# Later conditioning multiplied during the values' stage, its rows summed in one PSUM bank, and spread by one float32r product each

## The chip, the cores and the metric

The kernel runs on one core of one Trainium2 chip. The metric is the device time of one execution in microseconds (us), lower is better; each number of a set of runs is their median.

## What is computed

The reference is a transformer layer (retention, a convolution branch, a gated merge, a hierarchical mixture of 32 experts) followed by two mixer layers. For this change only the conditioning of the first layer matters: a vector `c` of 1024 numbers goes through silu and is multiplied by `w_ada` (1024 x 6144), and the 6144 results are six vectors that shift, scale and gate the tokens.

```python
s_lat = jax.nn.silu(c)
mod_lat = s_lat @ p['w_ada'] + p['b_ada']
sh_m, sc_m, gt_m, sh_f, sc_f, gt_f = jnp.split(mod_lat[:, None, :], 6, axis=-1)
u_lat = _modulate(h_lat, sh_m, sc_m)
...
mix = _merge_branches(o, g, glu, gates, p)
h_lat = _layernorm(ALPHA * h_lat + gt_m * mix, p['ln1_g'], p['ln1_b'])
moe = _hier_moe(_modulate(h_lat, sh_f, sc_f), p)
h_lat = _layernorm(ALPHA * h_lat + gt_f * moe, p['ln2_g'], p['ln2_b'])
```

The first two vectors (`sh_m`, `sc_m`) are needed before anything else. The last four (4096 columns, called `tail` in the kernel) are needed only after the mixing product; they are "the later conditioning".

## The kernel before, in words

**Data and stages.** There are 256 tokens, as two tiles of 128 (`NT`). Weights come from HBM in *units* of 512 rows by 512 columns (1 MB), through a ring of `RING2` = 4 slots. The stages run in this order: glu (8 units), keys k (4 units), values v (8), queries q (4), g (8), gate (8), then the output stage: `ret` (8 units), `conv` (4) and `mix` (4), with the 16 units of `tail` among them, then router and 32 experts, then the two mixer layers. Key and value units are multiplied for both the tokens (`lat`) and the context (`ctx`), so a key or value unit is 48 products, any other unit 24.

**One weight unit's way.** SyncE issues the load of unit n once unit n-4 is done (`unit`, L590 to L595: it waits for `unit_done` >= n-3). A unit of float32 weights is used as a sum of two float32r parts: ScalarE copies the leading part into one of two buffers (`lead`, L2557, `leading_part`, L2547, recorded at L2550; it waits for the load and for the unit two places earlier to be done), VectorE makes the remainder (`own_remainder`, L1534), and TensorE multiplies (`gemm_unit`, L800; `both_unit`, L987, for keys and values). The 16 tail units skip this: they are used straight from the ring in float32. The order of loads is the order of the list `units` (L233 to L259), and each engine's instructions are written out by hand in the order in which they run.

**PSUM.** Eight banks are used as four pairs. `take` and `take_next` (L318, L336) write a plan: which pair each result uses, and as which of its users. `claim(key)` on TensorE (L788) waits until all earlier users of the pair were emptied; `evacuate` and `freed` on the emptying engine count that. In the values' stage the plan goes round: `v_lat0` in pair 0, `v_ctx0` in 1, `kT1` in 2, `v_lat1` in 3, `v_ctx1` in 0, and so on (L356).

**ScalarE in the values' stage** (L2666 to L2693), a pattern that repeats for each tile t; `both_v(t)` empties `v_lat` t and `v_ctx` t:

```python
lead("v", 2, 0)
lead("v", 2, 1)
both_v(1)
context_state(0)
decay_keys(2)
decay_keys(3)
```

**TensorE in the values' stage** (L1042 to L1046): `both_tile("v", 0)`, a turn of roped keys, then for t = 1 to 3 `both_tile("v", t)` and `context_state(t - 1)`.

**The later conditioning, before.** A tail block t is 512 columns, two units. `tail_unit` (L1118, products at L910 in `row_products`) multiplies the 32-column stationary `s_cols` (16 copies of silu(c), 16 of silu(c_ctx)) by the four 128-row parts of a unit, each into its own quarter of 32 partitions; `product_rows` (L2566) has ScalarE copy the result to SBUF; `spread_tail` (L923) makes two products into the second bank: the bias (float32r, L927) and `pick` times those rows (float32, L928), which adds the four quarters and spreads the sum over all 128 partitions. `spread` (L2776) has ScalarE copy that to where VectorE uses it. Blocks 0 to 5 and spreads 0 to 5 stand before the end of the mixing product, blocks 6 and 7 and spreads 6 and 7 after it, the last unit between the two router products `route(0)` and `route(1)` (L1197 to L1202).

**SyncE's queue around the change.** One queue carries all loads, in program order, and a wait in it holds everything behind it. After the load of `(glu, 2, 1)` it issues six small loads (L692 to L697: `c_rows`, `c_rope1`, the router's weights and biases); the next is the weight unit `(glu, 3, 0)`. The experts' weights (2 MB each) have nine places; `(0, gate)`, `(0, up)` and `(2, down)` go out during the gate and output stages, the others in `first_experts` (L700), after the mixing product, the last tail units and `mod_spread` 8.

**VectorE around the change.** `modulate(1, 0)`, `u_rest(1, 0)`, then `gated(0)` (L1605 to L1656), which needs the glu results; later `lo_of` (the remainders) among many `conv_taps`; `rope_q(0)` at L1740.

## Time and profile before

| | |
|---|---|
| Median of 3 runs | 1558.88 us (1558.36 to 1559.94) |
| The profiled execution: its own time is given as the span | 1555.3 us |
| Busy in that span | TensorE 1482.4 us (95%), VectorE 708.1 (46%), ScalarE 573.0 (37%), GpSimd 411.2 (26%) |
| Moved by DMA | 381.18 MB, mean 245 GB/s |
| Chain that ended last | TensorE 77%, DMA 10%, VectorE 4%, ScalarE 3% |

The span runs from the first instruction of the profiled execution to its last; the runs' times include what lies around it, 3.6 us between the span and the median. The share of busy time is a mean over stages with different limits, so each stage has to be read by itself. In the rows, PE is TensorE's products, PEld its weight loads, ACT ScalarE, DVE VectorE, SPq SyncE's queue. A float32 product is recorded as two matmuls (x8 for the four products of a tail unit), a float32r product as one.

### The profile page before, as it was taken

How to read it: one execution, taken by the hardware profiler on the slowest of the kernel's cores; microseconds unless marked ns; L12 is line 12 of the kernel's file. 1: busy time of each engine (PE TensorE's matmuls, PEld its weight loads, DVE VectorE, ACT ScalarE, POOL GpSimd, SP SyncE). 2: the span in 40 equal slices, each digit the busy share in tenths (PEclk: the TensorE clock that was granted, in tenths of full speed). 3: DMA queues.
4: the chain of work that ended last, by engine and by line, in shares of the span. 5: the costliest groups of instructions: out<-in, count | busy, mean ns of one | idle time of the engine just before them, and what ended most of it. 6: DMA issues, size and time to landing. Idle time of an engine off the chain costs nothing.

```text
span 1555.3 us, 22931 instructions
## 1 busy us (share of the span) xinstructions
PE 1482.4 (95%) x9454; PEld 1027.3 (66%) x9454; DVE 708.1 (46%) x1292; ACT 573.0 (37%) x778; POOL 411.2 (26%) x314
## 2 busy tenths in 40 slices
PE   5999999999999899999999999799999899999998
PEld 3787888888767543444443443378888678878786
DVE  2469988575545831211212111326423634333674
ACT  2431424454343311222221221334445355364554
POOL 0000000010000100000000000259878785857564
PEclk9999999999999999999999999999999999999999
DMA  9732224326689999999999999656456343434432
GB/s 321 242 117 82 82 82 156 124 97 240 245 304 331 344 410 427 426 426 428 428 427 427 427 430 426 247 181 230 156 171 216 134 162 109 151 120 136 136 109 95
DMA packets 108738, 381.18 MB, mean 245 GB/s; under 512 B 7782, under 2 KB 9614, under 8 KB 94958
## 3 DMA queue, kind: packets, MB, share of 16 engines
q1 hardware_dynamic: 108654, 380.02, 64.8%
q8 instruction: 58, 0.95, 0.3%
q14 instruction: 26, 0.21, 0.0%
HBM read 378.95 MB, written 1.05 MB: 244 GB/s over the span
## 4 chain that ended last, share of the span: by engine, by line
PE 77%; DMA 10%; DVE 4%; ACT 3%; POOL 1%; issue 1%; SPq 0%; DVEq 0%; ACTq 0%; POOLq 0%
PE ps L812 12%; PE ps L813 12%; PE ps L821 12%; PE ps L1234 11%; DMA arena<-in_w_exp_up 9%; PE ps L1244 5%; PE ps L1005 3%; PE ps L1004 3%; PE ps L1011 3%; PE ps L1255 2%; PE ps L895 2%; PE ps L1265 1%; PE ps L1401 1%; POOL w_lo L2469 1%; DMA ring<-in_w_ret_out 1%
## 5 line engine op out<-in xcount | busy, mean ns | idle before, releaser
L2469 POOL TENSOR_TENSOR w_lo<-ring,w_hi 128x512 fp32r<-128x512 f32 x280 | 375.0, 1376 | 128.0 <-ACT w_hi L2550 116.3
L2550 ACT ACTIVATE w_hi<-ring 128x2048 fp32r<-128x2048 f32 x130 | 246.8, 1912 | 292.8 <-PE ps L821 130.2
L812 PE MATMUL ps<-w_hi,xt_hi 128*128 128x512 f32 x512 | 202.0, 395 | 0.0
L813 PE MATMUL ps<-w_hi,xt_lo 128*128 128x512 f32 x480 | 187.0, 390 | 0.0
L1538 DVE TENSOR_TENSOR w_lo<-ring,w_hi 128x2048 fp32r<-128x2048 f32 x60 | 138.0, 2302 | 68.9 <-ACT w_hi L2550 68.5
L1234 PE MATMUL ps<-arena 128*32 128x512 f32 x1408 | 155.3, 593 | 7.1 <-DMA arena<-in_w_exp_up 6.1
L812 PE MATMUL ps<-w_hi,yt_hi 128*128 128x512 f32 x352 | 138.6, 394 | 2.8 <-ACT w_hi L2550 2.4
L2469 POOL TENSOR_TENSOR w_lo<-ring,w_hi_ahead 128x512 fp32r<-128x512 f32 x8 | 9.9, 1270 | 475.0 <-ACT w_hi_ahead L2874 472.3
L821 PE MATMUL ps<-w_lo,xt_hi 128*128 128x512 f32 x512 | 126.7, 390 | 1.7 <-POOL w_lo L2469 1.7
L1234 PEld LDWEIGHTS ps<-arena 128*32 128x32 f32 x1408 | 48.5, 110 | 110.9 <-issue 109.7
L2132 DVE TENSOR_SCALAR selT<-ps 128x256 fp32r<-128x256 f32 x32 | 13.6, 425 | 232.5 <-ACT arena L2889 232.5
L2887 ACT ACTIVATE arena<-ps 128x512 f32<-128x512 f32 x32 | 34.6, 1082 | 211.2 <-PE ps L1234 211.2
L812 PEld LDWEIGHTS ps<-w_hi,xt_hi 128*128 128x128 f32 x512 | 96.1, 188 | 24.5 <-issue 4.8
L821 PEld LDWEIGHTS ps<-w_lo,xt_hi 128*128 128x128 f32 x512 | 96.0, 188 | 22.1 <-POOL w_lo L2469 2.1
L813 PEld LDWEIGHTS ps<-w_hi,xt_lo 128*128 128x128 f32 x480 | 90.2, 188 | 18.2
L2476 POOL TENSOR_SCALAR arena<-arena 128x4 f32<-128x4 f32 x4 | 8.6, 2153 | 351.4 <-DVE arena L1778 351.4
L1632 DVE SCALAR_TENSOR_TENSOR arena<-arena 128x256 f32<-128x256 f32 x240 | 96.6, 478 | 0.0
L813 PE MATMUL ps<-w_hi,ut_lo_lat 128*128 128x512 f32 x224 | 87.4, 390 | 0.0
L821 PE MATMUL ps<-w_lo,yt_hi 128*128 128x512 f32 x352 | 87.1, 389 | 0.0
L812 PEld LDWEIGHTS ps<-w_hi,yt_hi 128*128 128x128 f32 x352 | 66.1, 188 | 22.8 <-issue 6.2
L2125 DVE SCALAR_TENSOR_TENSOR ye_lo<-ps,arena,ye_hi 128x512 fp32r<-128x512 f32 x31 | 23.3, 751 | 122.3 <-ACT ye_hi L2882 122.3
L1244 PE MATMUL ps<-arena 128*32 128x512 f32 x672 | 76.5, 595 | 1.1 <-DVE arena L2134 1.1
(327 smaller groups left out, 2348.3 us busy)
## 6 DMA issues: line engine op xcount, KB each, us to landing
arena<-in_w_exp_gate SPq DMA_DIRECT2D x22, 2048.0 KB, 24.1
arena<-in_w_exp_up SPq DMA_DIRECT2D x22, 2048.0 KB, 28.6
arena<-in_w_exp_down SPq DMA_DIRECT2D x21, 2048.0 KB, 27.8
ring<-in_w_in SPq DMA_DIRECT2D x40, 1024.0 KB, 5.1
ring<-in_b_w_in SPq DMA_DIRECT2D x40, 1024.0 KB, 5.1
ring<-in_a_w_in SPq DMA_DIRECT2D x24, 1024.0 KB, 5.2
ring<-in_w_exp_down SPq DMA_DIRECT2D x11, 2048.0 KB, 26.7
ring<-in_w_exp_gate SPq DMA_DIRECT2D x10, 2048.0 KB, 24.2
```

The source lines that it names most:

```text
L812: pe.matmul(o[:, tt, :], hi[:, k, x_], w[:, c, :], start=(bias is None and j == 0 and c == 0), stop=False)
L813: pe.matmul(o[:, tt, :], lo[:, k, x_], w[:, c, :], start=False, stop=False)
L821: mm = pe.matmul(o[:, tt, :], hi[:, (UC * j + c + at) % (UC * nk), x_], w_lo2[:, slots_of[n], c, :], start=False, stop=(j == nk - 1 and c ...
L1004: pe.matmul(o[:, tt, :], yt_hi[:, 8 * s + k, x_], w[:, c, :], start=False, stop=False)
L1005: pe.matmul(o[:, tt, :], ut_lo[s][:, k, x_], w[:, c, :], start=False, stop=False)
L1011: mm = pe.matmul(o[:, tt, :], yt_hi[:, 8 * s + UC * j + c, x_], w_lo2[:, slots_of[n], c, :], start=False, stop=(j == 1 and c == UC - 1))
L1234: mm = pe.matmul(ps[SLOTS * i + 32 * q:SLOTS * i + 32 * (q + 1), 0, :], x_, places[m, GATE + i][:, k, :], start=(k == 0), stop=(k == KC - 1))
L1244: mm = pe.matmul(ps[SLOTS * half + 32 * q:SLOTS * half + 32 * (q + 1), 3, :], hT[:, r, 32 * q:32 * (q + 1)], down_rows(m, r, half), start= ...
L1538: dve.tensor_tensor(w_lo2[:, slots_of[n]], ring[:, slots_of[n]], w[:, :, :].bitcast(F32), ALU.subtract).then_inc(S("w_lo_vector"), 1)
L1632: ins = dve.scalar_tensor_tensor(conv[:, k, :], z, cwT[:, k, j:j + 1], conv[:, k, :], ALU.mult, ALU.add)
L2469: ins = pool.tensor_tensor(w_lo2[:, slots_of[n], k, :], ring[:, slots_of[n], k, :], w[:, k, :].bitcast(F32), ALU.subtract)
L2550: act.activation(part_of(n)[1][:, :, :], ring[:, slots_of[n]], ACT.Copy).then_inc(S("w_hi_full"), 1)
```

## The change

Six things change together.

1. **Order of the units.** The 16 tail units move from the output stage to the values' stage: after each of the eight value units come two tail units, on TensorE and in SyncE's list of loads. The blocks after unit `(v, t, j)` are the two units of block 2t + j.
2. **Form of the products.** All 64 products of the later conditioning add up in one PSUM bank, `tail_rows`, in pair 3. The stationary operand is a window of 32 columns on `s_window`, where columns 7 and 15 hold silu(c) and the others zero; the window of block t starts at column 7 - t, so block t lands in rows t and 8 + t of each quarter and adds zero to the others.
3. **PSUM plan.** `tail_rows` holds pair 3 from the first block to `split_tail`, so the values' stage has three pairs: `v_lat` t always in 0, `v_ctx` t always in 1, `kT1` and the states in 2. The first q tile takes pair 0.
4. **Bias and spread.** SyncE loads the bias twice into `tail_sum`, which VectorE has cleared; SyncE waits for that clearing after the load of `(glu, 2, 1)`, ahead of the six small loads. `split_tail` (VectorE, before `rope_q(0)`) adds the rows and the bias and splits the sum into two float32r parts. A spread is then one float32r product, in the output stage. ScalarE's eight copies of product rows, the second load of `pick` and the second `conditioning` go.
5. **After the mixing product.** No blocks and no spreads are left there; 56 filling products (`stay_busy`) stand before the first turn of `h`. `(2, gate)` is loaded when the second mix unit is done, ahead of `(0, down)` and `(2, up)`.
6. **Memory.** The DMA scratch shrinks from 16384 to 256 bytes, and the arena grows by what is freed.

ScalarE's order in the values' stage is not touched. The diff, cut to its core:

```diff
+        stream("k", w_in, KCOLS, 2)
+        for t in range(4):
+            for j in range(2):
+                stream_unit("v", w_in, VCOLS[t], t, j)
+                for i in range(2):
+                    stream_unit("tail", w_ada, 4 + 2 * t + j, 2 * t + j, i)
...
-        take_next("v_lat0", "v_ctx0", ("kT", 1), "v_lat1", "v_ctx1", ("S", 0), "v_lat2", "v_ctx2", ("S", 1), "v_lat3", "v_ctx3", ("S", 2))
+        take("v_lat0", 0)
+        take("v_ctx0", 1)
+        take("tail_rows", 3)
+        take(("kT", 1), 2)
+        for t in range(1, 4):
+            take("v_lat%d" % t, 0)
+            take("v_ctx%d" % t, 1)
+            take(("S", t - 1), 2)
+        turns[0] = 4
...
                 if n == at_unit["gate", 2, 1]:
-                    sp.wait_ge(S("ret_exps"), H)
-                    sp.dma_start(pick[1], a["c_pick"]).then_inc(S("load_pick"), 16)
...
                 if n == at_unit["glu", 2, 1]:
+                    sp.wait_ge(S("bias_cleared"), 2)
+                    for part in range(2):
+                        sp.dma_start(tail_sum[8 * part:8 * (part + 1)], a["b_ada"][0:1, 2 * D:6 * D].rearrange("o (r c) -> (o r) c", c=W)).then_inc(S("load_bias"), 16)
+                    sp.dma_start(tail_cols, a["c_tail"]).then_inc(S("load_bias"), 16)
                     for name, v in (("c_rows", row_fb), ("c_rope1", rope1)):
...
             def first_experts():
+                sp.wait_ge(S("unit_done"), max(n for n in range(n_before) if slots_of[n] in (0, 1)) + 1)
+                expert_load(2, 2, GATE)
                 sp.wait_ge(S("unit_done"), end_of("mix", 1))
                 expert_load(0, 0, DOWN)
-                for part, slots in ((GATE, (0, 1)), (UP, (2, 3))):
-                    sp.wait_ge(S("unit_done"), max(n for n in range(n_before) if slots_of[n] in slots) + 1)
-                    expert_load(2, 2, part)
+                expert_load(2, 2, UP)
...
             def spread_tail(t):
-                pe.wait_ge(S("mod_rows"), 4 + t + 1)
-                o = buf(("tail", t))
-                pe.matmul(o[:, 1, :], hot[:, BIAS_ROWS["tail"] + t:BIAS_ROWS["tail"] + t + 1].broadcast_to([P, P]), bias_parts[:, :], start=True, stop=False)
-                pe.matmul(o[:, 1, :], pick[1][:, 0, :], mod_rows[1][:, t % 2, :], start=False, stop=True).then_inc(S("mod_spread"), 1)
+                pe.wait_ge(S("bias_ready"), 2)
+                o = claim(("tail", t))
+                pe.matmul(o[:, 1, :], tail_hot[:, t:t + 1].broadcast_to([P, P]), tail_parts[:, :], start=True, stop=True).then_inc(S("mod_spread"), 1)
...
+            def tail_unit(t, j):
+                n = at_unit["tail", t, j]
+                if (t, j) == (0, 0):
+                    claim("tail_rows")
+                    pe.wait_ge(S("s_ready"), 2)
+                o = buf("tail_rows")
+                pe.wait_ge(S("w_full%d" % slots_of[n]), 16 * fills[n])
+                for c in range(UC):
+                    quarter = slice(32 * c, 32 * (c + 1))
+                    mm = pe.matmul(o[quarter, 0, :], s_window[:, UC * j + c, 7 - t:39 - t], ring[:, slots_of[n], c, :],
+                                   start=(t == 0 and j == 0), stop=(t == 7 and j == 1))
+                mm.then_inc(S("unit_done"), 1)
+
+            def value_tile(t):
+                for j in range(2):
+                    both_unit("v", t, j)
+                    for i in range(2):
+                        tail_unit(2 * t + j, i)
+
+            value_tile(0)
             turn_roped("k_roped", 1, ("kT", 1))
             for t in range(1, 4):
-                both_tile("v", t)
+                value_tile(t)
                 context_state(t - 1)
...
             pe.wait_ge(S("load_router"), 64)
+            stay_busy(claim("router"), 56)
             turn_h(0)
             route(0)
-            tail_unit(7, 1)
             turn_h(1)
             route(1)
-            spread_tail(7)
             turn_logits()
...
+            dve.memset(tail_sum, 0.0).then_inc(S("bias_cleared"), 1)
+            link(dve.memset(s_window, 0.0))
+            settle()
+            link(dve.tensor_copy(s_window[:, :, 7:8], sT[:, 0:KC].unsqueeze(2)))
+            dve.tensor_copy(s_window[:, :, 15:16], sT[:, 0:KC].unsqueeze(2)).then_inc(S("s_ready"), 1)
             gated(0)
...
+            def split_tail():
+                dve.wait_ge(S("load_bias"), 192)
+                dve.wait_ge(S("bias_cleared"), 2)
+                dve.wait_ge(S("unit_done"), end_of("tail", 7))
+                link(dve.tensor_copy(tail_hot[:, :], tail_cols[:, 0:8]))
+                dve.scalar_tensor_tensor(tail_sum, buf("tail_rows")[:, 0, :], tail_cols[:, 10:11], tail_sum, ALU.add, ALU.add).then_inc(S("pair_free%d" % plan["tail_rows"][0]), 1)
+                pair_evacuated(dve, "tail_rows")
+                link(dve.tensor_copy(tail_lead[:, :], tail_sum))
+                link(dve.tensor_scalar(tail_low, tail_sum, tail_cols[:, 9:10], None, ALU.mult))
+                settle()
+                dve.scalar_tensor_tensor(tail_parts[:, :], tail_lead[:, :].bitcast(F32), tail_cols[:, 8:9], tail_low, ALU.mult, ALU.add).then_inc(S("bias_ready"), 1)
+
+            split_tail()
             rope_q(0)
```

## Rows read from the trace of the kernel before

**Rows 1.** The page, part 2: GB/s that the DMA engines moved, in 40 equal slices.

```profile
GB/s 321 242 117 82 82 82 156 124 97 240 245 304 331 344 410 427 426 426 428 428 427 427 427 430 426 247 181 230 156 171 216 134 162 109 151 120 136 136 109 95
```

**Rows 2.** Busy by stage: PE, PEld, DVE, ACT, POOL, granted clock, DMA share, GB/s.

```profile
137.00:161.00 24.00, 24.00 (x112) 19.85 (x111) 23.85 (x50) 5.71 (x5) 0.00 (x0) 1.00 0.27 89
...
400.00:460.00 60.00, 57.64 (x275) 39.28 (x273) 28.92 (x21) 24.19 (x19) 0.00 (x0) 1.00 0.82 294
...
570.00:600.00 30.00, 30.00 (x300) 12.42 (x300) 6.65 (x18) 5.69 (x12) 0.00 (x0) 1.00 1.01 427
```

**Rows 3.** Chain that ended last, output stage: start us, us, what.

```profile
404.91 1.00 PE ps L910 x8
405.90 0.43 PE ps L812
...
434.26 0.86 PE ps L928 x2
...
488.66 1.85 PE ps L910 x16
...
513.62 1.81 PE ps L821 x8
515.43 2.71 PE ps L910 x24
```

**Rows 4.** Timeline of ScalarE, values' stage: start us, us, instruction, idle before.

```profile
160.95 1.92 ACT L2550 ACTIVATE w_hi<-ring 128x2048 fp32r<-128x2048 f32 x1 [9.01 <-PE ps L1011]
162.78 2.83 ACT L2523 ACTIVATE arena<-ps 128x1024 f32<-128x1024 f32 x3
```

**Rows 5.** Timeline of TensorE, values' stage.

```profile
160.75 1.03 PE L895 MATMUL ps<-arena 128*128 128x128 f32 x8
...
184.45 3.62 PE L1034 MATMUL ps<-arena 128*128 128x256 f32 x16
```

**Rows 6.** Timeline of SyncE's queue, first and third of three loads in a row.

```profile
404.94 0.37 SPq L595 DMA_DIRECT2D ring<-in_w_ret_out  x1
...
405.96 0.41 SPq L595 DMA_DIRECT2D ring<-in_w_ada  x1
```

**Rows 7.** DMA issues from 404 to 406.5 us: KB each, us to landing.

```profile
ring<-in_w_ret_out SPq DMA_DIRECT2D x1, 1024.0 KB, 5.0
arena<-in_x SPq DMA_DIRECT2D x1, 1024.0 KB, 7.1
ring<-in_w_ada SPq DMA_DIRECT2D x1, 1024.0 KB, 9.2
```

**Rows 8.** Timeline of SyncE's queue, first stage.

```profile
47.06 0.51 SPq L693 DMA_DIRECT2D arena<-in_c_rows  x1
...
48.79 4.46 SPq L695 DMA_DIRECT2D arena<-in_w_router_exp  x1
...
57.06 69.61 SPq L595 DMA_DIRECT2D ring<-in_w_in  x9
```

**Rows 9.** Timeline of VectorE, first stage: the product that the new clearing precedes.

```profile
73.56 1.22 DVE L1612 TENSOR_TENSOR arena<-ps,arena 128x1024 f32<-128x1024 f32 x1
```

**Rows 10.** Timeline of TensorE, first stage: bias rows of the last glu tile.

```profile
76.62 0.71 PE L798 MATMUL ps<-bias_parts,hot 128*128 128x512 f32 x2
```

**Rows 11.** DMA issues from 57 to 58 us: KB each, us to landing.

```profile
ring<-in_w_in SPq DMA_DIRECT2D x1, 1024.0 KB, 5.8
```

**Rows 12.** Busy time and granted clock after a pause of TensorE, columns as in rows 2.

```profile
522.00:529.00 7.00, 5.89 (x32) 3.47 (x30) 6.46 (x10) 2.03 (x3) 2.12 (x1) 0.54 1.02 435
```

**Rows 13.** Chain that ended last, from the router to the first expert.

```profile
524.06 3.63 PE ps L1185 x16
...
532.11 1.94 PE ps L1185 x16
...
546.52 7.11 PE ps L1234 x64
```

**Rows 14.** Chain that ended last, end of the experts.

```profile
945.57 36.50 DMA arena<-in_w_exp_up
```

More of the change, by code:

```diff
@@ L40 @@
 RING = 6
-ARENA = 53200 - RING * UC * W
-FLAG_AT = 16512
+SCRATCH = 256
+FLAG_AT = SCRATCH + 128
 RING_AT = FLAG_AT + 32
 ARENA_AT = RING_AT + 4 * RING * UC * W
+ARENA = (229344 - ARENA_AT) // 4
+PLACE = KC * W
 HI = 3
@@ L198, in build @@
         o = o_sm
+        cwT = const(KC, 32)
         lg = const(2 * H)
@@ L250, in build @@
             stream_unit("glu", w_in, GLU[t], t, j)
-        for name in ("k", "v", "q", "g", "gate"):
+        w_ada = a["w_ada"][0]
+        stream("k", w_in, KCOLS, 2)
[4 more added lines that the diff above has]
+                    stream_unit("tail", w_ada, 4 + 2 * t + j, 2 * t + j, i)
+        for name in ("q", "g", "gate"):
             stream(name, w_in, IN_COLS[name], 2)
         for name, t, j in OUT_ORDER:
-            w = {"ret": "w_ret_out", "tail": "w_ada", "conv": "w_conv_out", "mix": "w_mix_out"}[name]
-            stream_unit(name, a[w][0], 4 + t if name == "tail" else t, t, j)
+            w = {"ret": "w_ret_out", "conv": "w_conv_out", "mix": "w_mix_out"}[name]
+            stream_unit(name, a[w][0], t, t, j)
         n_before = len(units)
@@ L505, in build @@
         cv_lo = single_pass("cv_lo", KC, T, on=o_tmp)
-        o_log = o_cn + 2 * NT * T
-        s_cols = [carve(KC, 2, 16, on=o_kT)[0], carve(KC, 2, 16, on=o_log)[0]]
-        pick = [carve(2, P, on=o_kT + 1024)[0], carve(2, P, on=o_log + 256)[0]]
-        mod_rows = [carve(2, W, on=o_qT)[0], carve(2, W, on=o_tmp + 2048)[0]]
+        s_cols, _ = carve(KC, 2, 16, on=o_kT)
+        pick, _ = carve(2, P, on=o_kT + 1024)
+        mod_rows, _ = carve(2, W, on=o_qT)
+        tail_sum, _ = carve(W, on=o_ex)
+        tail_low, _ = carve(W, on=o_ex + W)
+        tail_lead = single_pass("tail_lead", W, on=o_ex + 2 * W)
+        tail_parts = single_pass("tail_parts", W, on=o_ex + 3 * W)
+        s_window, _ = carve(KC, 40, on=o_ex + 4 * W)
+        tail_cols, _ = carve(12, on=o_ex + 4 * W + 320)
+        tail_hot = single_pass("tail_hot", 8, on=o_ex + 4 * W + 336)
         x_pair, _ = carve(KC, P, on=free0 + 3072)
@@ L1116, in mix_unit @@
                 gemm_unit("mix", t, j, ot_hi, ot_lo, bias=BIAS_ROWS["mix"] + t, between=between)
-            def tail_unit(t, j):
-                n = at_unit["tail", t, j]
-                o = claim(("tail", t)) if j == 0 else buf(("tail", t))
-                pe.wait_ge(S("w_full%d" % slots_of[n]), 16 * fills[n])
-                row_products(o, j, s_cols[1], ring[:, slots_of[n]]).then_inc(S("unit_done"), 1)
             def turn_conv(c):
@@ L1182, in route @@
                 pair_evacuated(pe, ("eT", tt))
-                o = claim("router") if tt == 0 else buf("router")
+                o = buf("router")
                 for k in range(KC):
@@ L1851, in _ @@
             lo_of("gate", 2, 1)
-            conditioning(s_cols[1])
             lo_of("gate", 3, 0)
@@ L2781, in _ @@
             lead("ret", 0, 2)
-            product_rows("tail", 0, 4)
+            spread(0)
+            spread(1)
             lead("ret", 0, 3)
-            spread(0)
+            spread(2)
             lead("ret", 1, 0)
-            product_rows("tail", 1, 5)
+            spread(3)
             act.wait_ge(S("cz_normed"), 1)
@@ L2789, in _ @@
             lead("ret", 1, 1)
-            spread(1)
+            spread(4)
             lead("ret", 1, 2)
-            product_rows("tail", 2, 6)
-            spread(2)
+            spread(5)
             lead("ret", 1, 3)
-            product_rows("tail", 3, 7)
+            spread(6)
             lead("conv", 0, 0)
+            spread(7)
             lead_part("cvT", 0, xt2_hi)
-            spread(3)
             lead_part("cvT", 1, xt2_hi)
@@ L2838, in _ @@
             logits_left(1)
-            spread(7)
             act.wait_ge(S("half_set"), 1)
@@ L3042, in bias_columns, with tail_columns @@
     return out
+def tail_columns():
+    out = np.zeros((P, 12), np.float32)
+    for q in range(4):
+        for part in range(2):
+            r = 32 * q + 8 * part + np.arange(8)
+            out[r, np.arange(8)] = 1
+            out[r, 8] = 1 - 2 * part
+            out[r, 9] = part
+    out[[4, 5, 12, 13], 10] = 1
+    return out
 def tables():
```

81 lines of the change are left out of this document (24 added, 57 removed).

## The prediction, made before the result was known

> **What bounds the kernel now.** I read the page's throughput line first [rows 1]: the values' stage moves about 82 GB/s, the output stage 245 to 331, the experts 427 to 430. Then busy time by stage [rows 2]: in the values' stage TensorE is busy 24.00 of 24.00 us; in the output stage 57.64 of 60, with 2.4 us of pauses; among the experts the DMA engines are full (share 1.01). So up to the mixing product each us of TensorE is a us of the run, and after it the stream of expert weights sets the end, as its places only come free with that product. Third, the chain through the output stage [rows 3] has the conditioning's products (L910) and spreads (L928) on it.
>
> Durations are those of the profiled execution, whose span is 1555.3 us; the median of the runs is 1558.88, some 3.6 us of it outside the span. I add the sum to the median and take those 3.6 us as unchanged. About 0.2% (3 us) is what a measurement here can tell from no change.
>
> **Part 1, taken from the output stage.** Twelve of the 16 conditioning blocks lie before the end of the mixing product: eight alone at 1.00 us and two pairs at 1.85 [rows 3], together 11.7. After each of these ten places the next product takes 0.43 instead of 0.23, so 2.0 more. Six spreads lose their float32 product of 0.86 each, 5.2; the bias product beside it stays as the one new product, two more of which come in at 0.23 (1.81 us for eight), so 0.5 back. The 2.4 us of pauses are waits for weights that shared SyncE's queue with the conditioning's; without those blocks half the loads are left, one a unit. Sum: 20.8 less.
>
> **Part 2, put into the values' stage.** All 16 blocks run there, in eight pairs after eight units: 8 x (1.85 + 0.2) = 16.4 more, on a TensorE without a pause to hide it [rows 2].
>
> **Part 3, the claims.** This is where I expect the loss. The eight conditioning rows keep one of the four PSUM pairs for the whole stage, so `v_lat` t now always takes pair 0, which `v_lat` t-1 just held (before, the pairs rotated). ScalarE empties it in `both_v(t-1)`, and its order is unchanged: `lead(v, t, 1)` comes first. In the old kernel that lead ran the moment the unit before ended, at 160.95, with its weights long there, and the three evacuations after it took 2.83 [rows 4]; TensorE was on another pair meanwhile. Now the ring's four slots hold a value unit and its two blocks, so the load of `(v, t, 1)` waits for the unit four places ahead of it, the last block unit after `(v, t-1, 1)`. Counted from the end of that block: three loads queue up within 1.9 us. Three that were issued at 404.94 to 405.96 [rows 6] landed 5.0, 7.1 and 9.2 after their own issue [rows 7], the third 10.2 after the first; the same here lands `(v, t, 1)` at 10.2 - 1.9 = 8.3. Then the lead, 1.92, and a third of 2.83, 0.94 [rows 4]: pair 0 is free at 11.2. Behind TensorE's claim stands everything else on that engine; what it still has to do first is a turn of keys, 1.0, before tile 1, and a context state, 3.6, before tiles 2 and 3 [rows 5]. Waits: 10.2 + 7.6 + 7.6. The first q tile claims pair 0 as well, but its second load is the first of its group: 5.0 - 1.9 + 1.92 + 0.94 - 3.6 = 2.4. Sum 27.8. Bounds: if each load lands after 5.0 as when alone, 6.9 + 4.3 + 4.3 + 2.4 = 17.9; if after 9.2, 30.5. I take the back-to-back rows, as three are issued.
>
> The Trainium skill (DMA: Bandwidth & Descriptors, Bandwidth) puts a 1 MB transfer at 6.15 us and 341 GB/s, so by its figures, as an estimate, the third would land some 2 us later and the sum be 6 us higher; the trace's 2.1 us between landings is quicker, and it decides.
>
> **Part 4, SyncE's new wait.** After issuing the load of `(glu, 2, 1)` SyncE waits for VectorE's clearing of `tail_sum`, which stands behind `u_rest(1, 0)`, that is, where `gated(0)` starts today, 73.56 [rows 9]. Queued behind that wait: three new small loads, the six of L693 to L697, then the weights of `(glu, 3, 0)`, which today go out at 57.06 [rows 8]. Clearing takes half a us; three issues at 0.5 are 1.5; the six took 47.06 to 57.06, in a queue full of other loads, and I take off 4.0 of the 4.46 that the router's waited in it, leaving 6. The load goes out at 81.6, lands 5.8 later [rows 11], its lead takes 1.92: 89.3. TensorE wants it at 76.62 + 0.71 = 77.3 [rows 10]. Wait 12.0. Bounds: 9 if the six take 3 (0.5 each), 16 if 10.
>
> **Part 5, the clock.** After a pause of a few us the granted clock stood at 0.54 for 7 us [rows 12], mostly at the lower of its two levels, 1.2 GHz; that cost 0.46 x 7 = 3.2 us of work at 2.4. Five new pauses: between 0 and 16. I take 2.2 each, 11, since the work behind them is denser.
>
> **Part 6, from the mixing product to the experts.** The four last blocks and two spreads go. Today they stand partly in a wait for the norm; one block and the low clock lie on the chain: the first router product took 3.63, the second 1.94 [rows 13]. The 56 filling products keep the clock up, so expert 0 starts some 2.3 us sooner after the mixing product (31.1 today, 515.43 to 546.52). The expert weights that waited for the last blocks go out earlier. Today the 86 loads from expert 3's first to the last `up`, 180.4 MB at 427 GB/s, take 422.4 us and end at 945.57 + 36.50 = 982.1 [rows 14], as if begun at 559.7, though their first place was free at 553.6: 5.9 us of backlog, which goes. Together at most 8.2, at least 0; I take 7.0, because the queue then starts cold.
>
> **At no cost.** `split_tail` on VectorE, five operations on half the columns of the 1.22 us product [rows 9], some 3 us, comes before `rope_q(0)`; its result is wanted only after two more q units of 24 x 0.226 = 5.4 [rows 3] and a context state. Without that cover it would cost its 3 us once. ScalarE's eight row copies go from an engine that is not the bound (24 of 60 [rows 2]); the new spreads' copies keep their length. The smaller DMA scratch moves addresses only, as SyncE issues every load here.
>
> **Sum.** -20.8 + 16.4 + 27.8 + 12.0 + 11 - 7.0 = +39.4, so 1558.9 + 39.4 = 1598.
>
> **The rivals.**
> *The covers hold (faster).* One mechanism, in SyncE's queue: the loads of the last glu tile and of each tile's second value unit are in time, so neither claim nor lead waits and no clock falls. Price: 27.8 + 12.0 + 11 back, 39.4 - 50.8 = -11.4, 1547. It decides only if the load of `(v, t, 1)` is issued some 10 us sooner than the end of the last block, and that of `(glu, 3, 0)` 12 us sooner than the clearing allows. For it: today both are (lead at 160.95 without a DMA wait). Against: the semaphores named above. 8%.
> *Only SyncE's wait bites.* The claims find pair 0 free: 39.4 - 27.8 - 8.8 of clock = +2.8, 1562, within measurement of no change. 4%.
> *The clock stays low longer,* at the full 3.2 a pause, with claims and wait at their upper bounds: +16.4 + 30.5 + 16 + 16 - 20.8 + 0 = +58, 1617. 8%.
> *The change doesn't do what it says:* the single product per spread could be no cheaper than the pair it replaces. That is 5.2 more, inside the range.
>
> **How the numbers follow.** The forecast, 1598, holds 80%. Its low end with all lower bounds is -20.8 + 16.4 + 17.9 + 9 + 0 - 8.2 = +14.3, 1573; the high end, 1617. I reach for 1572 to 1616, leaving out the faster rival and the one without claims. Chances: faster 0.08, same 0.04 (the second rival), slower 0.88.
>
> **What would show it.** In the changed kernel's waits TensorE must wait for ScalarE's evacuation (L2523) three times for 4 to 11 us in the values' stage, with ScalarE itself waiting there for the ring's DMA; once 9 to 16 us at the last glu tile, with SyncE waiting on VectorE; a clock of 0.5 behind each; the output stage some 20 us shorter and without L910; the experts' first product some 29 us after the mixing product. No pauses on those two lines would make the prediction wrong in kind; shorter ones only in size.

## The result, and the profile after

The changed kernel took **1604.26 us** (median of 4 runs, 1602.25 to 1608.26) beside 1558.63 us for the kernel before on the same chip: ratio **1.0296**, 95% interval 1.0275 to 1.0317. The forecast was 1598, range 1572 to 1616, slower. The profiled execution of the changed kernel is the slowest of its four: its span is 1606.5 us, 51.2 more than that of before.

The granted clock in 40 slices of the span, in tenths of full speed, in the kernel before:

```profile
PEclk9999999999999999999999999999999999999999
```

The clock and the throughput in the changed kernel (beside [rows 1]):

```profile
PEclk9989888999999989999999999989999999999999
...
GB/s 323 126 184 79 157 157 157 203 157 105 186 190 248 219 300 420 426 425 427 430 423 427 422 427 426 396 98 217 202 157 210 143 163 136 116 151 109 154 105 92
```

The clock has fallen in the slices of the last glu tile and of the values' stage (in the first stretch of that stage it stood at 1.00 before [rows 2]), and the experts' plateau of about 427 GB/s begins later. What TensorE waited for in the changed kernel (total, times, longest):

```profile
PE ps L821 <- ACT arena L2556: 30.0, 4, 11.3
...
PE ps L1252 <- issue: 10.0, 2, 5.5
PE ps L835 <- ACT w_hi L2583: 8.9, 1, 8.9
```

L821 is the bias rows' product that begins a tile, so the first row is the four claims. Each of them in TensorE's timeline (in brackets the idle time just before and who ended it), after the start of the values' stage at 150.46:

```profile
150.46 0.47 PE L821 MATMUL ps<-bias_parts,hot 128*128 128x512 f32 x1
...
189.84 1.22 PE L821 MATMUL ps<-bias_parts,hot 128*128 128x512 f32 x2 [11.30 <-ACT arena L2556]
...
230.89 1.22 PE L821 MATMUL ps<-bias_parts,hot 128*128 128x512 f32 x2 [8.13 <-ACT arena L2556]
...
271.77 1.22 PE L821 MATMUL ps<-bias_parts,hot 128*128 128x512 f32 x2 [7.98 <-ACT arena L2556]
...
307.27 1.22 PE L821 MATMUL ps<-bias_parts,hot 128*128 128x512 f32 x2 [2.59 <-ACT arena L2556]
```

SyncE's queue and ScalarE ahead of the first of them:

```profile
175.69 1.39 SPq L617 DMA_DIRECT2D ring<-in_w_ada  x2
177.57 0.72 SPq L617 DMA_DIRECT2D ring<-in_w_in  x1
```

```profile
186.96 1.91 ACT L2583 ACTIVATE w_hi<-ring 128x2048 fp32r<-128x2048 f32 x1 [11.71 <-DMA ring<-in_w_in]
188.78 2.84 ACT L2556 ACTIVATE arena<-ps 128x1024 f32<-128x1024 f32 x3
```

The load of `(v, 1, 1)` goes out behind two conditioning blocks, and the lead on it begins 9.4 us after its issue, 11.3 after that of the first of the three. ScalarE stands idle for 11.71 us waiting for it, and the emptying that frees pair 0 is the next thing in its order. Before, the same lead ran without any wait for a DMA [rows 4]. The start of this stage was itself late, by 12.6 us (137.84 before). The first stage, on SyncE and on TensorE:

```profile
74.22 0.65 SPq L713 DMA_DIRECT2D arena<-in_b_ada  x2
...
79.46 0.98 SPq L617 DMA_DIRECT2D ring<-in_w_in  x2
```

```profile
87.43 0.80 PE L835 MATMUL ps<-w_hi,yt_hi 128*128 128x512 f32 x1 [8.94 <-ACT w_hi L2583]
```

SyncE issues the new loads at 74.22, and the weights of `(glu, 3, 0)`, which went out at 57.06 [rows 8], at 79.46. Last, two of the new spreads (L950), and the way from the mixing product (L844) to expert 0 (L1252):

```profile
473.17 0.63 PE L950 MATMUL ps<-tail_parts,tail_hot 128*128 128x512 f32 x2
...
561.76 1.98 PE L844 MATMUL ps<-w_lo,ot_hi 128*128 128x512 f32 x8
563.58 6.29 PE L911 MATMUL ps<-arena 128*128 128x256 bf16 x56
...
572.23 1.94 PE L1204 MATMUL ps<-arena 128*36 128x128 f32 x16 [1.11 <-ACT arena L2556]
576.12 1.27 PE L1197 MATMUL ps<-arena 128*128 128x128 f32 x8 [1.95 <-DVE arena L1999]
578.50 3.63 PE L1204 MATMUL ps<-arena 128*36 128x128 f32 x16 [1.11 <-ACT arena L2556]
...
582.85 5.75 PE L911 MATMUL ps<-arena 128*128 128x256 bf16 x32
...
594.19 1.07 PE L1252 MATMUL ps<-arena 128*32 128x512 f32 x8 [1.04 <-DVE arena L2114]
```

Two spreads take 0.47 us, until the next product at 473.64. In [rows 13] the first router product took 3.63 us and the second 1.94; now it is the other way round. From the end of the mixing product to expert 0 there are 30.4 us, 31.1 before.

**Where the time is**, read along TensorE. The values' stage starts 12.6 us late. The first product behind `ret_unit(0, 0)` comes at 473.17 (404.91 before [rows 3]), 68.3 late, so the stretch between added 55.7. The mixing product ends at 563.74 (515.43), 48.3 late: the output stage gave back 20.0. Expert 0 starts 47.7 late. From there to the start of the last scattering product (the one that adds an expert's result to the tokens) the kernel before takes 443.5 us and this execution 447.4; the 3.9 more are looked into below.

### The profile page after: what moved, and what is told of

It reads as the page before. It is cut to its first block, busy times and chain, and to the rows that moved or that the text cites. A ratio compares the mean times of both kernels' runs of the same rounds, so it can differ in the third digit from the quotient of the medians.

```text
span 1606.5 us, 23007 instructions
## 1 busy us (share of the span) xinstructions
PE 1495.4 (93%) x9494; PEld 1036.4 (65%) x9494; DVE 711.8 (44%) x1299; ACT 568.4 (35%) x770; POOL 411.3 (26%) x314
## 4 chain that ended last, share of the span: by engine, by line
PE 81%; DMA 4%; DVE 4%; ACT 3%; issue 2%; POOL 1%; SPq 0%; ACTq 0%; DVEq 0%; POOLq 0%
PE ps L1252 13%; PE ps L835 12%; PE ps L836 12%; PE ps L844 12%; PE ps L1262 6%; PE ps L1026 3%; PE ps L1027 3%; PE ps L1033 3%; PE ps L1273 3%; DMA ring<-in_w_in 2%; DMA arena<-in_w_exp_up 2%; PE ps L1283 2%; PE ps L918 1%; ACT w_hi L2583 1%; PE ps L1419 1%
## 5 line engine op out<-in xcount | busy, mean ns | idle before, releaser
L1252 PE MATMUL ps<-arena 128*32 128x512 f32 x1408 | 158.9, 604 | 11.5 <-issue 10.0
L835 PE MATMUL ps<-w_hi,yt_hi 128*128 128x512 f32 x352 | 140.2, 398 | 9.4 <-ACT w_hi L2583 8.9
L844 PE MATMUL ps<-w_lo,xt_hi 128*128 128x512 f32 x512 | 126.7, 390 | 1.7 <-POOL w_lo L2502 1.7
L1252 PEld LDWEIGHTS ps<-arena 128*32 128x32 f32 x1408 | 47.2, 112 | 119.2 <-issue 118.0
L844 PEld LDWEIGHTS ps<-w_lo,xt_hi 128*128 128x128 f32 x512 | 96.0, 188 | 22.1 <-POOL w_lo L2502 2.2
L836 PEld LDWEIGHTS ps<-w_hi,xt_lo 128*128 128x128 f32 x480 | 90.2, 188 | 18.2
L844 PE MATMUL ps<-w_lo,yt_hi 128*128 128x512 f32 x352 | 87.1, 389 | 0.0
L1026 PE MATMUL ps<-w_hi,yt_hi 128*128 128x512 f32 x192 | 78.8, 411 | 0.0
L1262 PE MATMUL ps<-arena 128*32 128x512 f32 x672 | 76.5, 595 | 1.1 <-DVE arena L2167 1.1
```

The costliest lines, as they stand in the source:

```text
L835: pe.matmul(o[:, tt, :], hi[:, k, x_], w[:, c, :], start=(bias is None and j == 0 and c == 0), stop=False)
L836: pe.matmul(o[:, tt, :], lo[:, k, x_], w[:, c, :], start=False, stop=False)
L844: mm = pe.matmul(o[:, tt, :], hi[:, (UC * j + c + at) % (UC * nk), x_], w_lo2[:, slots_of[n], c, :], start=False, stop=(j == nk - 1 and c ...
L1026: pe.matmul(o[:, tt, :], yt_hi[:, 8 * s + k, x_], w[:, c, :], start=False, stop=False)
L1252: mm = pe.matmul(ps[SLOTS * i + 32 * q:SLOTS * i + 32 * (q + 1), 0, :], x_, places[m, GATE + i][:, k, :], start=(k == 0), stop=(k == KC - 1))
L1262: mm = pe.matmul(ps[SLOTS * half + 32 * q:SLOTS * half + 32 * (q + 1), 3, :], hT[:, r, 32 * q:32 * (q + 1)], down_rows(m, r, half), start= ...
```

## The experiments

Twelve kernels: e1 to e4, e5 to e8 and e9 to e12 each ran on one chip, beside runs of the kernel before, to which the ratios are taken. (The profile of e6 and e7 was their only run, so they stand below and not in the table.)

| run | median us | ratio (95%) | first block | expert 0 | experts | pauses for issue |
|---|---|---|---|---|---|---|
| changed kernel | 1604.26 | 1.0296 (1.0275 to 1.0317) | 162.5 | 594.2 | 447.4 | 2 |
| e1_order | 1567.16 | 1.0058 (1.0038 to 1.0078) | 162.6 | 556.5 | 443.6 | 0 |
| e2_late_loads | 1592.66 | 1.0210 (1.0179 to 1.0241) | 151.1 | 581.7 | 445.6 | 1 |
| e3_both | 1555.67 | 0.9974 (0.9954 to 0.9994) | 152.8 | 546.9 | 444.0 | 1 |
| e4_fillers | 1602.78 | 1.0286 (1.0255 to 1.0317) | 163.4 | 589.2 | 443.6 | 0 |
| e5_filled_turn | 1562.72 | 1.0002 (0.9976 to 1.0027) | 150.9 | 544.1 | 453.3 | 3 |
| e8_late_clearing | 1561.57 | 0.9994 (0.9970 to 1.0017) | 150.0 | 543.7 | 452.5 | 3 |
| e9_changed_again | 1604.97 | 1.0299 (1.0277 to 1.0321) | 162.5 | 594.3 | 444.1 | 0 |
| e10_fillers_again | 1601.63 | 1.0279 (1.0259 to 1.0299) | 162.1 | 591.2 | 443.2 | 0 |
| e11_both_again | 1554.63 | 0.9993 (0.9974 to 1.0013) | 151.1 | 545.0 | 445.1 | 1 |
| e12_both_late_clearing | 1554.21 | 0.9975 (0.9961 to 0.9989) | 149.9 | 543.9 | 443.9 | 0 |

From the fourth column on these are times of the profiled execution, in us: the first conditioning product, the first product of expert 0, from there to the start of the last scattering product, and TensorE's pauses of 4.3 to 5.5 us among the experts that the profile puts down to "issue". In the kernel before they are 546.5, 443.5 and 0; its first value unit ends where the block would begin, at 149.8.

**e1_order: the order of ScalarE alone.**

```diff
             lead("v", 1, 0)
+            both_v(0)
             lead("v", 1, 1)
-            both_v(0)
```

and the same for tiles 2 and 3 and for q tile 0.

> The changed kernel with one thing else: ScalarE empties v tile t-1 before it rounds the second unit of v tile t (and empties v tile 3 before it rounds the second unit of q tile 0). Theory (the claims of pair 0 wait because the emptying stands behind a lead whose load comes late): the four waits of TensorE on the emptying, 30.0 us, go to under 2, and the low clock behind them, 2.4 + 2.3 + 2.2 + 1.6 = 8.5 us worked out from the granted clock behind each, goes as well: 1604.3 - 38.5 = 1566 (1562 to 1570). Rival (the late load itself holds TensorE, whatever the order): the waits move to the weights of the second unit, and the time stays within 5 us of 1604.

The four waits are gone and expert 0 starts 37.7 us sooner. Only one wait stands between the first conditioning block and `ret_unit(0, 0)`, and it is new; the other late weights are untouched (TensorE's waits):

```profile
PE ps L835 <- ACT w_hi L2583: 8.8, 1, 8.8
...
PE ps L844 <- DVE w_lo L1553: 1.2, 1, 1.2
```

The 1567.2 fit the theory's 1566, and the rival falls: the late load as such costs nothing, since TensorE wants that unit only a whole unit later. The new wait of 1.2 us is `split_tail`: it stands on VectorE ahead of the remainder of a q unit. In e12 the same wait, 1.33 us, with VectorE's rows:

```profile
270.87 0.17 DVE L1766 CAST tail_hot<-arena 128x8 fp32r<-128x8 f32 x1
...
272.59 0.75 DVE L1772 SCALAR_TENSOR_TENSOR tail_parts<-tail_lead,arena 128x512 fp32r<-128x512 f32 x1
...
277.15 2.28 DVE L1554 TENSOR_TENSOR w_lo<-ring,w_hi 128x2048 fp32r<-128x2048 f32 x1
```

It takes 2.4 us, from 270.87 until the rope begins at 273.26. In the changed kernel, whose TensorE pauses in the claims, no such wait shows.

**e2_late_loads: SyncE's wait alone.**

```diff
-                if n == at_unit["glu", 2, 1]:
+                if n == at_unit["k", 0, 1]:
                     sp.wait_ge(S("bias_cleared"), 2)
...
+                if n == at_unit["glu", 2, 1]:
                     for name, v in (("c_rows", row_fb), ("c_rope1", rope1)):
...
```

The loads of `tail_sum` and `tail_cols` stay behind the wait and move with it.

> The changed kernel with SyncE's wait for the clearing and the three loads behind it moved from ahead of the small loads at (glu, 2, 1) to the load of (k, 0, 1). Theory (SyncE's wait holds up the weights of the last glu tile): TensorE's wait of 8.9 us at the last glu tile goes, and with it up to 2.5 us of low clock; the 1.2 us that VectorE's clearing itself takes ahead of the gates stay: 1604.3 - 11.4 = 1593 (1590 to 1596). Rival (the weights are late because the six small loads share the queue, or because VectorE's clearing holds up the gates): at most 3 us come back, 1601 or more.

1592.7, as the theory had it. The wait at the last glu tile is gone, the claims are as they were:

```profile
PE ps L822 <- ACT arena L2557: 30.0, 4, 11.2
```

The first conditioning block comes 11.5 us sooner, of which 8.9 are the wait; expert 0 comes 12.5 sooner.

**e3_both: both edits.**

> Both edits together, the order of ScalarE and the place of SyncE's wait. Theory (two separate losses ahead of the experts, each passed on whole): 1604.3 - 38.5 - 11.4 = 1554.4 (1550 to 1559), that is, within 0.5% of the kernel before, as what is left of the change is +16.4 for the blocks, -20.1 in the output stage, and nothing or a little loss between there and the stream of the experts. Rival (the time given back ahead of the stream is partly lost at its start): 1560 or more.

1555.7, inside the theory's bounds. Against the changed kernel's median e1_order gives back 37.1 us, e2_late_loads 11.6 and both together 48.6 (on two chips, on which the kernel before has medians 1.1 us apart), so the two losses are separate.

**e4_fillers: the clock.**

```diff
             def value_tile(t):
+                if t:
+                    stay_busy(buf("tail_rows")[:, 1:2, :], (0, 90, 62, 62)[t])
```

> The changed kernel with products that nobody reads put into the first three claims' pauses (90, 62 and 62 of 256 bf16 columns into the unused bank of the conditioning's pair); the waits stay. Theory (the pauses cost 30.0 us and on top of that a lower clock for about 10 us behind each): the clock behind the three stays at full speed and 2.4 + 2.3 + 2.2 = 6.9 us come back: 1597 (1595 to 1600). Rival (the low clock behind a pause lies beside another wait, on the lead and the remainder of the next unit, and costs nothing): 1604 to 1606, whatever the clock.

The median, 1602.8, is above the theory's bounds and its interval holds both answers. In the profile the stretch from the first v bias product to the last q bias product takes 234.0 us, 239.8 in the changed kernel: 5.8 less. So it was run again, below.

**e5_filled_turn: the way to expert 0.**

```diff
             route(0)
+            stay_busy(buf("router")[:, 1:2, :], 16)
             turn_h(1)
```

> The kernel with both edits, and 16 products that nobody reads ahead of the second turn for the experts, in the 1.93 us in which TensorE waits there for VectorE. It asks why the stretch from the end of the mixing product to the first product of expert 0 is 30.6 us (30.4 in the changed kernel) and not the 28.8 of the prediction. Theory (the low clock moved from the first router product to the second, 3.63 instead of 1.94 us, and everything behind it waits): the second takes 1.94 and the stretch is 28.9 (28.5 to 29.3); the time goes down by 1.7, to 1554. Rival (VectorE's norm and ranking end last, whatever the router product takes): the stretch stays at 30.2 or more.

Both missed. TensorE's timeline:

```profile
528.83 1.94 PE L1205 MATMUL ps<-arena 128*36 128x128 f32 x16 [1.11 <-ACT arena L2558]
...
537.25 0.19 PE L1228 MATMUL ps<-hits_b,before_b 128*128 128x32 bf16 x1 [2.22 <-DVE hits_b L2081]
...
539.28 3.64 PE L1275 MATMUL ps<-sel,h_part 128*128 128x128 bf16 x48
```

The second router product did come down to 1.94, but then TensorE waits 2.22 for VectorE's ranking, the clock falls there, and the selection takes 3.64 instead of the 2.84 that it takes in the other runs (4.47 in e8_late_clearing). The way is 29.8 us (30.4 in e8_late_clearing), not 28.9. The low clock is moved on, not removed. The time, level with the kernel before, has another cause, the three pauses for issue in the table.

**e6_late_expert2: is there a backlog?**

```diff
-                sp.wait_ge(S("unit_done"), max(n for n in range(n_before) if slots_of[n] in (0, 1)) + 1)
-                expert_load(2, 2, GATE)
                 sp.wait_ge(S("unit_done"), end_of("mix", 1))
                 expert_load(0, 0, DOWN)
+                sp.wait_ge(S("h_ready"), NT)
+                expert_load(2, 2, GATE)
                 expert_load(2, 2, UP)
```

> The kernel with both edits, but two loads of expert 2, gate and up, 2.1 MB each, go out only when the norm for the experts is done, some 12 us after the mixing product instead of 11 before it and with it. It asks whether the stream of the experts carries a backlog from the loads ahead of it, as the prediction had it. The measure is the stretch from the first product of expert 0 to the last scattering product, 443.5 us where no pause for issue falls into it (each such pause, some 5 us, adds up to 2). Theory (no backlog: what was loaded ahead is done before expert 3's first place comes free, and the stretch is set from there on): 443.5, within 1, besides such pauses. Rival (a backlog, which grows by the 4.2 MB that are held back, 9.8 us at 427 GB/s, less what idle DMA time takes up): 447 or more without a pause for issue.

446.2 us, without a pause for issue: between the two, 2.7 over 443.5 (one run, 1555.5 us). So loads that are held back can reach the end of the stream, but only what idle DMA time does not take up. What idle time there is stands in the 7.28 us from expert 0's first product to the freeing of expert 3's first place; the last column is GB/s, the one before it the DMA engines' share. The kernel before, then e1_order, then e6:

```profile
546.52:553.80 7.28, 7.28 (x66) 2.55 (x66) 5.69 (x8) 0.15 (x1) 0.00 (x0) 1.00 0.98 389
```

```profile
556.46:563.74 7.28, 7.28 (x66) 2.55 (x66) 5.70 (x8) 0.15 (x1) 0.00 (x0) 1.00 0.43 165
```

```profile
545.11:552.39 7.28, 7.28 (x66) 2.55 (x66) 5.69 (x8) 0.15 (x1) 0.00 (x0) 1.00 1.00 421
```

In the kernel before the DMA engines were full here, and with e1's order more than half of their time is idle; yet the stretch is 443.5 and 443.6 us. The first load of expert 3 shows the same (KB, us from issue to landing; the kernel before, e1, e6):

```profile
arena<-in_w_exp_gate SPq DMA_DIRECT2D x1, 2048.0 KB, 10.1
```

```profile
arena<-in_w_exp_gate SPq DMA_DIRECT2D x1, 2048.0 KB, 10.1
```

```profile
arena<-in_w_exp_gate SPq DMA_DIRECT2D x1, 2048.0 KB, 12.7
```

In the kernel before it landed no later than in e1, so what was queued ahead of it had been moved by then, and to be rid of it gained nothing. In e6 it landed 2.6 us later, about what the stretch is longer.

**e7_quarter_blocks: why the load lands late.**

```diff
-                sp.dma_start(ring[:, k], src.rearrange("(k p) c -> p k c", p=P)).then_inc(S("w_full%d" % k), 16)
+                if n in whole_tail:
+                    sp.dma_start(ring[:, k, 0:1], src.rearrange("(k p) c -> p k c", p=P)[:, 0:1]).then_inc(S("w_full%d" % k), 16)
+                else:
+                    sp.dma_start(ring[:, k], src.rearrange("(k p) c -> p k c", p=P)).then_inc(S("w_full%d" % k), 16)
...
-                    mm = pe.matmul(o[quarter, 0, :], s_window[:, UC * j + c, 7 - t:39 - t], ring[:, slots_of[n], c, :],
+                    mm = pe.matmul(o[quarter, 0, :], s_window[:, UC * j + c, 7 - t:39 - t], ring[:, slots_of[n], 0, :],
```

> The changed kernel with the loads of the 16 conditioning blocks cut to a quarter, 256 KB instead of 1 MB (the products use that quarter four times: three quarters of the conditioning's weights are left out); order of ScalarE and places as in the changed kernel. Theory (the weights of a value tile's second unit land late because two full blocks share the queue, as the prediction priced it with landings of 5.0, 7.1 and 9.2 us): they land 5 to 5.6 after their issue instead of 9.3, and the claims' waits go from 11.3, 8.1, 8.0 to 7.4, 4.2, 4.1 (each within 0.6). Rival (the load is late because its place comes free late, whatever stands in the queue): the waits stay within 1 us of 11.3, 8.1, 8.0.

Only its values' stage is read, as what follows depends on the conditioning (its whole time, 3065 us, says nothing here).

```profile
177.91 1.35 SPq L619 DMA_DIRECT2D ring<-in_w_ada  x2
179.79 0.88 SPq L621 DMA_DIRECT2D ring<-in_w_in  x1
```

```profile
186.63 1.91 ACT L2587 ACTIVATE w_hi<-ring 128x2048 fp32r<-128x2048 f32 x1 [11.69 <-DMA ring<-in_w_in]
```

The lead begins 6.8 us after the load's issue instead of 9.4, and the waits are 8.8, 6.2 and 6.0 instead of 11.3, 8.1 and 8.0. Both missed. The waits fell by 2.0 to 2.5 us each, so the bytes ahead in the queue do count, against the rival; but 1.5 MB less of them saved only 2.6 us of the landing, and the theory's 5 to 5.6 is too short. Most of each wait is left: the load still goes out only when its place comes free, and its landing, the lead and the emptying come after that.

**e8_late_clearing: the clearing moved behind `gated(1)`,** on top of e5, with SyncE's wait at the load of `(v, 0, 1)`.

> The filled turn's kernel, and VectorE's clearing for the conditioning's rows moved from ahead of the gates of the last glu tile to behind the second gates, with SyncE's wait moved on to the load of the second unit of v tile 0. Theory (the clearing keeps TensorE's turn of the gates waiting for 1.8 us, and the k stage begins that much later): the first conditioning product comes 1.2 to 2 us earlier than with the filled turn, and the time is 1552 to 1553, 0.3 to 0.4% under the kernel before. Rival (the k stage is set by the weights' loads and VectorE's remainders, so the clearing lies beside them): the first conditioning product comes within 0.5 us of the filled turn's, and so does the time within 1 us.

TensorE's wait for the gates is 0.7 instead of the changed kernel's 1.9:

```profile
PE ps L919 <- DVE arena L1629: 0.7, 1, 0.7
```

The first conditioning block comes 0.9 sooner than in e5, between the two expectations; the time, with the same three pauses for issue, says nothing of it.

**e9 to e12, on one chip.** The changed kernel unaltered, e4 again, e3 again, and e3 with the clearing moved.

> The changed kernel unaltered, as the measure of the three runs beside it on the same chip. Theory (its loss lies ahead of the experts, and the rest of the spread between its executions comes from pauses for issue among the experts): 1.029 times the kernel before, within 0.003; in its profile the stretch from expert 0's first product to the last scattering product is 443.5 us and up to 3.5 more for each pause for issue in it. Rival (the change lengthens the experts' stretch): over 446 without such a pause.

1.0299, and 444.1 us for the experts without a pause for issue, 0.6 over the kernel before: the change hardly lengthens that stretch. The first profile of this kernel, with two pauses, needs 447.4, so some 3.3 of the 51.2 us between the profiles go with them.

> The kernel with products in the claims' pauses once more, in more rounds and beside the changed kernel on the same chip. Theory (the low clock behind the claims costs time of the run): 5.8 us less than the changed kernel, as the profile of the first run had it between the first v bias product and the last q bias product; 4 to 8 less are taken as that. Rival (it is made good by other waits further on, so that the whole run does not show it): less than 2.5 us between the two medians.

3.3 us between the medians, between both. The profile says why it was not 5.8. Around the q claim, which had no fillers (columns as in [rows 2], the clock third from the end), e10:

```profile
306.00:320.00 14.00, 14.00 (x55) 11.32 (x54) 10.49 (x19) 5.81 (x10) 0.00 (x0) 0.87 0.35 107
```

And the same place in e4:

```profile
303.00:317.00 14.00, 13.14 (x58) 10.85 (x59) 12.75 (x23) 8.35 (x13) 0.00 (x0) 1.00 0.56 185
```

In e10 the clock fell behind the q claim's pause of 3.5 us, and to 0.89 in 230 to 245, behind a rest of 2.5 that the fillers had left; in e4 it stayed at 1.00 behind pauses of 3.3 and 2.5. From the first v to the last q bias product e10 takes 238.1 us and e4 234.0, 4.1 apart, and the clock that is missing in these two stretches (0.11 of 15 us, 0.13 of 14 us) makes 3.5 of it. So the low clock does cost time; the fillers keep it up in one execution and not in another.

> The kernel with both edits once more, on another chip than its first run. Theory (the two kernels with the filled turn came out level with the kernel before because of pauses for issue among the experts, three in each profile, which the kernel with both edits has less of): 0.997 to 0.9985 of the kernel before, with two such pauses or fewer in its profile. Rival (those pauses come with the chip or the moment, to every kernel alike, and the first run of both edits was a good moment): 0.9995 or more.

0.9993, between the two, with one pause for issue in the profile: whether this kernel beats the one before is not settled by its two runs.

> The kernel with both edits and VectorE's clearing moved behind the second gates, without the 16 products ahead of the second turn. Theory (the clearing's 1.2 us come back on TensorE's way, and the products are what brought the pauses for issue): 1 to 1.5 us less than the kernel with both edits beside it, and two or fewer pauses for issue among the experts. Rival (the clearing lies beside other waits, or the pauses come with any move of the code): within 0.7 us of the kernel with both edits, or above it, with three pauses.

0.9975 (0.9961 to 0.9989): in this set of runs **a quarter of a per cent faster than the kernel before**, and so faster than the changed one. In the profile the first conditioning block comes 1.2 us sooner than in e11 and expert 0 1.1; the medians are only 0.4 apart, which is the rival's size, but less than such medians can tell. There is no pause for issue among its experts. So the filled turn may have brought the three in e5 and e8, but one profile each doesn't show that.

## Why the prediction was right, and where it was not

| step of the forecast | us forecast | us measured | from |
|---|---|---|---|
| Part 1, output stage | -20.8 | -20.0 | 48.3 - 68.3 |
| Part 2, blocks in the values' stage | +16.4 | +16.7 | e12 beside before |
| Part 3, claims | +27.8 | +30.0 | TensorE's waits |
| Part 4, SyncE's wait | +12.0 | +10.1 | 87.43 - 77.3 |
| Part 5, clock | +11 | +11.5 | what is left of 12.6 and of 55.7 |
| Part 6, mixing product to experts | -7.0 | -0.7, and +0.6 among the experts | 30.4 - 31.1; 444.1 - 443.5 in e9 |
| sum | +39.4 | +48.2 | 47.9 in e9's span |

**The kind of loss was right.** The claims and SyncE's wait take the time, and e1, e2 and e3 show that they are the cause: undone one at a time they give back 37.7 and 12.5 us at expert 0, and with both undone the kernel is back at the time before. The first rival (covers hold) and the second (only SyncE's wait) fell with the two waits; of the third only the claims came near its bound (30.0 of 30.5). Of the signs, the longest claim (11.3) and the wait at the last glu tile (8.9) lie just outside what was named (4 to 11, 9 to 16). That the single spread is no cheaper fell too: the output stage is as short as forecast.

**Part 2.** From the first v bias product to the first product behind `ret_unit(0, 0)` e12 takes 285.1 us (137.81 to 422.9) and the kernel before 267.1; 1.3 of the 18.0 are the wait for `split_tail`. Left are 16.7.

**At no cost, `split_tail`.** In the changed kernel that held. But the forecast asked only who wants its result. The remainder of a q unit, which stands behind it on VectorE, comes later by it, and where the claims no longer wait (e1, e3, e11, e12) TensorE waits 1.2 to 1.3 us for that remainder.

**Part 3, the sizes.** 11.3 + 8.1 + 8.0 + 2.6 against 10.2 + 7.6 + 7.6 + 2.4: from the first of the three loads to the lead it is 11.3 us, where the rows of before gave 10.2. Counted from its own issue the third load landed after 9.3, 8.8 and 8.6 us in the three tiles, close to the rows' 9.2, by which the forecast had its upper bound of 30.5; the difference is that the first and the third issue lie 1.9 us apart here and 1.0 in the rows. (The forecast's 2.1 us between landings is the difference of times that count from three issues; the landings themselves were 2.5 and 2.7 apart.) The Trainium skill (DMA: Bandwidth & Descriptors, Bandwidth) has 6.15 us and 341 GB/s for 1 MB, by which, as an estimate, the third load would have landed some 2 us later than in those rows; the changed kernel lies halfway between. e7 shows that 2.0 to 2.5 us of each of the three long waits come from the bytes of the blocks ahead in the queue.

**Parts 4 and 5.** The start of the values' stage is 12.6 late. TensorE got to the weights of the last glu tile at 87.43 instead of 77.3, 10.1; 1.2 of it is the clearing ahead of the gates (e8). The forecast had 12.0, as it gave the three new issues 1.5 us and the six 6; they took 1.1 and 4.2 (74.22 to 75.31 to 79.46). The other 2.5 of the 12.6 are the low clock behind the wait; e2 gave them back with it. In the stretch behind, 55.7 less 16.7 and 30.0 leaves 9.0 for the clock behind four claims, 2.2 for each on the mean, as forecast. These 11.5 are a remainder, so that the column adds up by construction; worked out from the granted clock behind each claim, as for e1, the four are 8.5. The low clock shows in the clock's column behind the pause at the last glu tile, in the claim at 189.84 and behind it:

```profile
87.50:95.00 7.50, 7.50 (x23) 5.98 (x24) 5.80 (x7) 4.58 (x4) 0.00 (x0) 0.69 0.71 261
189.00:192.00 3.00, 2.17 (x5) 1.78 (x6) 3.00 (x4) 3.00 (x5) 0.00 (x0) 0.50 0.00 0
192.00:202.00 10.00, 10.00 (x39) 8.02 (x39) 7.91 (x20) 1.94 (x7) 0.00 (x0) 0.87 0.00 0
```

0.50 is the lower level, 1.2 GHz. e1 confirms the sum: 37.7 us sooner, with 1.2 of new wait, is 38.9, of which 30.0 are waits and 8.9 are left for the clock.

**Part 6 is the step that failed,** by 6.9 us of the 8.8 that the sum was short. Two terms of it were wrong.

*The 2.3 us for a sooner expert 0* were 0.7. The 56 filling products did keep the first router product at full clock (1.94 us), but TensorE then waited 1.95 us for VectorE, and the second router product and the next 32 fillers ran at the low clock: 3.63 and 5.75 us, where the kernel before took 1.94 [rows 13] and 3.67. e5 filled that wait, and the clock fell at the next one.

*The 5.9 us of backlog* were no queue. The forecast divided the bytes of 86 loads by 427 GB/s, worked back from the last landing, and took what was left over for a queue. In e1, whose DMA engines are more than half idle just ahead of it, the stretch from the issue of expert 3's first load to the landing of the last `up` is just as long, 428.4 us (428.3 before):

```profile
563.74:992.10 428.36, 417.89 (x4058) 176.28 (x4056) 81.86 (x225) 87.26 (x170) 0.00 (x0) 1.00 1.01 426
```

426 GB/s over it are some 182.4 MB, 2 MB more than the 86 loads: other loads that were moved in the same time and that the division left out, 4.7 us at 427 GB/s. Another 1.1 us are the stream's slower start, 404 GB/s in its first 20.22 us (412 before). Which loads the 2 MB are was not separated. The part as a whole, -0.1, lies just inside its bounds of -8.2 to 0.

The median lies 45.6 over before and not 48.2. Part of that is the profiled execution of the kernel before: each run whose span is on record takes 1.7 to 1.9 us more than it, not 3.6, so by estimate that execution was some 1.8 quicker than the median. The rest is within the spread between executions; e9 has 47.6 between its medians.

## What to carry to other kernels

When a result that took its buffers in turn gets a fixed one, look at what stands ahead of its emptying in the other engine's order: here a late load cost 30 us and a slower clock only because a lead that nobody needed yet stood before the emptying, and swapping two lines at each of four places returned it. A queue that waits for a semaphore delays everything behind it, so a small load that is wanted only 240 us later (in the changed kernel by `split_tail`, at 319) belongs behind the urgent ones. A stream that is full at the end is not shown to carry a backlog by dividing bytes by its steady rate: look how long its first load takes to land, and count all that moves in the stretch.

## What was not expected of the hardware

Among the experts TensorE sometimes stops for 4.3 to 5.5 us for no reason that the profile shows. In the profiled changed kernel twice, each ahead of an expert's first products:

```profile
818.19 9.27 PE L1252 MATMUL ps<-arena 128*32 128x512 f32 x64 [4.51 <-issue]
...
908.38 8.55 PE L1252 MATMUL ps<-arena 128*32 128x512 f32 x64 [5.53 <-issue]
```

They come some 89 us apart (90.2 here; 89.5 and 89.0 between the three of e5), which is six or seven experts, and with them the DMA queue for instructions carries more packets (packets, MB, share). The changed kernel's profile, then e5's; with no such pause it is 58 or 60, with one 67:

```profile
q8 instruction: 76, 1.25, 0.3%
```

```profile
q8 instruction: 86, 1.41, 0.4%
```

The trace also has them at the same places: in the changed kernel no packet of that queue starts between 725 and 812 us, and two start within each pause (812.6 to 818.2, then 902.9 to 908.4). In e9, without a pause, none starts from 725 to 985.

```profile
q8 instruction: 2, 0.03, 3.0%
```

```profile
q8 instruction: 2, 0.03, 4.5%
```

So they look like instructions that are fetched late; that the fetch is the cause was not tested. They occur in one execution of a kernel and not in another (e9 is the changed kernel with none), and each makes the experts' stretch 0.5 to 3.3 us longer, as the stream takes up part of it; some of the spread between executions comes from them. A change of 2 or 3 us here is better read from the place in the profile than from a median of a few runs.
